# Fourteen of 96 dot products of a layer on VectorE, another gather schedule, and later loads of x, in the expert layer of a decoder step

**Profile.** One profiled execution on the slowest core, in us unless ns is written; L12 is line 12 of the kernel. 1 busy time (PEld: TensorE's weight loads), 2 busy tenths in 40 slices (PEclk: granted clock), 3 DMA queues, 4 the chain that ended last, 5 costly groups with the idle time before them and its releaser, 6 DMA issues.

```text
span 2031.1 us, 36343 instructions
## 1 busy us (share of the span) xinstructions
PE 1960.4 (97%) x13324; PEld 1783.0 (88%) x13324; DVE 1132.1 (56%) x2628; ACT 601.9 (30%) x1267; POOL 1134.2 (56%) x840
## 2 busy tenths in 40 slices
PE   9999999999999999999999998999999999999997
PEld 8965456798999999989999887989999999999997
DVE  5425564427997588144444443269984881444443
ACT  6634443252244444400000251522444444000001
POOL 6811111172899999933333360728999999433330
PEclk9999999999999999999999998999999999999999
DMA  7549998646999989999999733469999999999994
GB/s 265 181 157 363 352 355 341 229 163 188 363 362 360 339 317 316 349 406 398 389 382 398 260 114 114 167 185 352 363 363 346 318 316 344 401 395 390 376 395 173
DMA packets 163624, 626.70 MB, mean 309 GB/s; under 512 B 19869, under 2 KB 20613, under 8 KB 154041
## 3 DMA queue, kind: packets, MB, share of 16 engines
q1 hardware_dynamic: 92712, 335.37, 44.7%
q0 software_dynamic: 70288, 288.00, 38.6%
q10 hardware_dynamic: 512, 1.87, 0.3%
HBM read 582.85 MB, written 42.30 MB: 308 GB/s over the span
## 4 chain that ended last, share of the span: by engine, by line
PE 79%; DMA 13%; DVE 3%; issue 2%; ACT 2%; POOL 1%; SPq 0%; POOLq 0%; ACTq 0%; DVEq 0%
PE pa L434 43%; PE pa L645 23%; DMA raw<-in_units 13%; PE pb L434 12%; POOL split L1842 1%; DVE big L1648 1%; ACT big L1305 0%; DVE big L1386 0%; DVE top L1384 0%; DVE xl L1398 0%; POOL split L1850 0%; DVE halves L1648 0%; DVE big L1767 0%; DVE big L1763 0%; PE pb L761 0%
## 5 line engine op out<-in xcount | busy, mean ns | idle before, releaser
L434 PE MATMUL pa<-big,raw 128*128 128x168 f32 (+1 forms) x4736 | 756.1, 320 | 20.1 <-DMA raw<-in_units 17.1
L434 PEld LDWEIGHTS pa<-big,raw 128*128 128x128 f32 x4736 | 709.0, 191 | 56.5 <-issue 13.8
L645 PE MATMUL pa<-big,raw 128*128 (+1 forms) x4096 | 611.1, 309 | 13.2 <-DMA raw<-in_units 11.9
L645 PEld LDWEIGHTS pa<-big,raw 128*128 128x128 f32 x4096 | 585.3, 190 | 36.1 <-issue 32.6
L1570 DVE SCALAR_TENSOR_TENSOR scb<-big,scb 128x1024 f32<-128x1024 f32 x120 | 154.8, 1290 | 193.0 <-DMA big<-in_units,big 193.0
L1922 POOL DMA_INDIRECT big<-in_units,big x126 | 138.9, 1103 | 203.5 <-PE pa L645 117.7
L434 PE MATMUL pa<-xh,split 128*128 128x264 f32 x1184 | 219.3, 285 | 4.2 <-POOL split L1842 2.4
L1021 ACT CAST split<-raw 128x512 fp32r<-128x512 f32 x152 | 87.5, 617 | 411.2 <-DMA raw<-in_units 339.5
L1842 POOL TENSOR_TENSOR split<-raw,split 128x512 fp32r<-128x512 f32 x128 | 163.4, 1299 | 51.6 <-ACT split L1021 51.5
L434 PEld LDWEIGHTS pa<-xh,split 128*128 128x128 f32 x1184 | 183.7, 188 | 7.9 <-issue 4.9
L1930 POOL TENSOR_TENSOR big<-big,x_rows_sb 128x1024 f32<-128x1024 f32 x80 | 189.6, 2370 | 1.5
(11 more groups left out here) (288 smaller groups left out, 2081.4 us busy)
## 6 DMA issues: line engine op xcount, KB each, us to landing
raw<-in_units SPq DMA_DIRECT2D x636, 512.0 KB, 6.2
big<-in_state_in POOLq DMA_DIRECT2D x20, 1024.0 KB, 9.5
out_state_out<-big POOLq DMA_DIRECT2D x20, 1024.0 KB, 9.8
halves<-in_state_in POOLq DMA_DIRECT2D x12, 1024.0 KB, 8.5
out_state_out<-halves POOLq DMA_DIRECT2D x12, 1024.0 KB, 11.5
out_c_prompt<-big POOLq DMA_DIRECT2D x4, 1024.0 KB, 7.3
x_rows_sb<-x_rows POOLq DMA_DIRECT2D x8, 512.0 KB, 11.6
big<-in_skeys POOLq DMA_DIRECT2D x2, 1024.0 KB, 6.9
```

The lines of the kernel that those rows point to most:

```text
L434: return pe.matmul(out, lhs, rhs, start=start, stop=stop)
L645: ins = pe.matmul(y_bank(c), ring[:, i % RING, c * P:(c + 1) * P], row, start=first and c % 2 == 0, stop=last, skip_group_check=True)
```

**Timings so far.**

| | before |
|---|---|
| time, median of 3 runs (lowest to highest) | 2032.41 us (2029.95 to 2032.86) |
| profiled execution: its time, its span | 2033.2 us, 2031.1 us |
| PE busy | 1960.4 us (97%) |
| POOL busy; DVE busy; ACT busy | 1134.2 us (56%); 1132.1 us (56%); 601.9 us (30%) |
| chain that ended last, by engine | PE 79%, DMA 13%, DVE 3% |
| U and other streamed products, L434 PE pa<-big,raw x4736 | 756.1 us busy, 20.1 us idle before |
| V, L645 PE pa<-big,raw x4096 | 611.1 us busy, 13.2 us idle before |
| DVE L1570, product and sum over 128x1024 f32, x120 | 154.8 us, 1290 ns each |
| POOL L1930, row times x, x80 of three forms | 189.6 us, 2370 ns each |
| DMA | 626.70 MB, mean 309 GB/s |

**Computes.**

```python
q = (xt @ w_q).reshape(T, P_HEADS, 2, D_KEY // 2)
sc = jnp.einsum('thpc,hpnc->thpn', q, subkeys)
top_s, top_i = lax.top_k(sc, P_TOPK)                  # 16 of 128, for both halves of the key
...
best_s, best_pos = lax.top_k(cand, P_TOPK)            # 16 of 16 x 16
gate = jax.nn.softmax(best_s, axis=-1)
...
ub = jnp.take(u, ib, axis=0)
a = jax.nn.gelu(jnp.einsum('td,ted->te', xb, ub), approximate=False)
vb = jnp.take(v, ib, axis=0)
return jnp.einsum('te,ted->td', a * gb, vb)
```

**Patch.** Of the 96 dot products of a layer, 14 are made by VectorE in one instruction with an accumulated output: three (38, 40, 42) between the choice of experts and the wait for the exponentials, three (46, 48, 50) after the first two sets of gates are prepared, and eight (56, 60, ... 84) after the sets 5, 7, ... 19. GpSimd and ScalarE leave these out; who waits for a dot product counts on the engine that makes it. The pace is 54 gathers at unit 86 (52 before) and 100 at unit 128 (92 before), and all 192 at unit 246 as before. Of the six loads of x for the gathered rows (`x_sp`, 512 KB each) only the first is issued ahead of the gathers; each other one is issued at the fifth gather of the group before it, and one semaphore counts them all.

```diff
-PACE = [(9, 0), (SPREAD_AT, 52), (NK, 92), (246, 2 * STEPS)]
+PACE = [(9, 0), (SPREAD_AT, 54), (NK, 100), (246, 2 * STEPS)]
+DOTS_EARLY = (38, 40, 42)
+DOTS_MID = (46, 48, 50)
+DOTS_LATE = {5 + 2 * j: 56 + 4 * j for j in range(8)}
+DVE_DOTS = DOTS_EARLY + DOTS_MID + tuple(DOTS_LATE.values())
+def dots_of(kind, k):
+    n = sum(d <= k for d in DVE_DOTS)
+    return n if kind == "dve" else k + 1 - n
...
             def add_dot(k):
-                act.wait_ge(sem("row_times_x"), STEPS * L + k + 1)
+                if k in DVE_DOTS:
+                    return
+                done = dots_of("act", STEPS - 1) * L + dots_of("act", k)
+                act.wait_ge(sem("row_times_x"), done)
...
+                    if dots_of("dve", k):
+                        act.wait_ge(sem("dve_dotted"), len(DVE_DOTS) * L + dots_of("dve", k))
...
+        def dot(L, k):
+            dve.wait_ge(sem("x_spread"), 16 * (GS * L + k // TOPK + 1))
+            dve.wait_ge(row_landed[k % BUFFERS], rows_in(L, k))
+            b = row_bufs[k % BUFFERS]
+            V.scalar_tensor_tensor(b, b, 1.0, x_sp[k // TOPK], ALU.mult, ALU.mult,
+                                   accum_out=dots[:, k:k + 1]).then_inc(sem("dve_dotted"), 1)
...
             V.engine_nop().then_inc(sem("best_shifted"), 1)
+            for d in DOTS_EARLY:
+                dot(L, d)
             dve.wait_ge(sem("best_exp"), L + 1)
...
                 hot_i(s)
+            for d in DOTS_MID:
+                dot(L, d)
             dve.wait_ge(sem("ones_written"), L + 1)
...
                     hot_i(s + 2)
+                if s in DOTS_LATE:
+                    dot(L, DOTS_LATE[s])
...
-            for g in range(GS):
+            def spread_x(g):
                 pool.dma_start(x_sp[g], bass.AP(xr.tensor, xr.offset + (L * TS + 16 * g) * D,
-                                                [[0, PH], [D, 16], [1, D]])).then_inc(sem(f"x_spread_{g}"), 16)
+                                                [[0, PH], [D, 16], [1, D]])).then_inc(sem("x_spread"), 16)
+            spread_x(0)
...
+                if q < STEPS and q % TOPK == 4 and q // TOPK + 1 < GS:
+                    spread_x(q // TOPK + 1)
...
                     if BUFFERS <= q < STEPS + BUFFERS:
-                        pool.wait_ge(sem("dot_done"), STEPS * L + q - BUFFERS + 1)
+                        kind = "dve" if q - BUFFERS in DVE_DOTS else "act"
+                        pool.wait_ge(sem("dve_dotted" if kind == "dve" else "dot_done"),
+                                     dots_of(kind, STEPS - 1) * L + dots_of(kind, q - BUFFERS))
...
-                if 0 <= k < STEPS:
-                    if k % TOPK == 0:
-                        pool.wait_ge(sem(f"x_spread_{k // TOPK}"), 16 * (L + 1))
+                if 0 <= k < STEPS and k not in DVE_DOTS:
+                    if k % TOPK <= 1:
+                        pool.wait_ge(sem("x_spread"), 16 * (GS * L + k // TOPK + 1))
```

More of the change, by code:

```diff
@@ L1107, in add_dot @@
                     o = slice(k - TOPK + 1, k + 1)
-                    act.wait_ge(sem("dot_done"), STEPS * L + k + 1)
+                    act.wait_ge(sem("dot_done"), done)
+                    if dots_of("dve", k):
+                        act.wait_ge(sem("dve_dotted"), len(DVE_DOTS) * L + dots_of("dve", k))
                     nc.scalar.activation(dots_g[:, o], dots[:, o], ACT.Gelu).then_inc(sem("dots_gelu"), 1)
```

**Predicted.** V was taken as bound by the DMA, the gate stretch by TensorE, the gathers of U by GpSimd. 2 x (10.6 - 5.9) = 9.4 us was to take 2032.4 to 2023 us, between 2009 and 2034.

**After the run.** The edit cost 0.84% of the run time.

The changed kernel takes 2049.3 us (median of 3 runs, 2046.31 to 2050.9) against 2032.41 us: a ratio of 1.0084, with a 95% interval of 1.0061 to 1.0107. It is slower. The profiled execution has a span of 2047.5 us, 16.4 us more than before.

What follows compares the result with a forecast made beforehand.

Steps and rivals of the forecast that it cites:

- the first step that failed: Before the gates: a load of x costs 1.47 us; two rows and about two loads cost 5.9 us a layer.
- about two of the late loads: In the stretch before the gates: about two loads of x and two rows are added, 2.1 MB or 5.9 us.
- the predicted range: Whole kernel: a time between 2009 and 2034 us, around a forecast of 2023 us.
- The eight rows out of V: In V of each layer: eight rows move to U, 4.19 MB less, saving 10.6 us of DMA at 396 GB/s.
- The dots on VectorE: 14 dots a layer at about 1.29 us hide in VectorE's waits and take 33 us a layer off GpSimd.
- The rival: Slower case: no DMA room beside the gates, U pays 17.6 us against 10.6, time 2046 us; slower had chance 0.18.

**Why the prediction was wrong.**

**What happened.** The main cause of the slowdown is the late loads of x, four of which run before the gates in each layer: their source pattern, `[[0, 8], [D, 16], [1, D]]`, has a leading dimension of 8, and such a load goes through 8 ways of the DMA at a time instead of 16. Put ahead of the gathers again, with the rest of the change kept, the kernel took 2028.5 us instead of 2049.3; left where the change put them, with the same 16 rows read eight times but the 16 rows outermost, 2032.9 us; reading 128 adjacent rows of u instead, 2014.7 us; with 128 different rows of u in eight separate runs, 2047.4 us. In the trace of the first load of the first layer, which has its queue to itself, 8 packets were in flight for most of its 5.4 us, and never over 11; with 128 adjacent rows it was most often 16 or 17, and the load took 1.9 us. The packets of the late loads, which run among gathers, were not counted. The Trainium skill, "DMA: Bandwidth & Descriptors", section "Rules for kernel authors", states that an outermost dimension under 16, "e.g. a leading zero-stride broadcast of c copies", confines a DMA to at most that many engines; the packets in flight agree.

**How 1.5 us became 3 to 6.** The prediction charged a load of x by its bytes: 512 KB at 357 GB/s, 1.47 us. This price is the first step that failed, and the one that made the kernel slower; what the change would save in V is the second (below). Behind a load the DMA stayed full while its rate fell to about 250 GB/s; with 128 different rows in eight runs a gather near a load took 10.6 us to land and a unit of weights 7.3 us, with one run of 128 rows 7.4 and 6.0 us. That the units wait for the half of the DMA that carries the load would fit this, but is not shown: no record here names a DMA engine. TensorE, with four buffers of weights, ran dry: after one load it did 64 records in 15 us instead of 111, a loss of 6.4 us, the last 5 us of them at a granted clock of 0.50 (its level of 1.2 GHz) after it had stood still. The stretch before the gates grew by 16.1 and 16.4 us in the two layers.

**How many loads.** The prediction put about two of the late loads into that stretch; four were issued in it in each layer (in layer 0 at 512.7, 575.7, 637.7 and 691.5 us). With two rows more at 1.47 us each, (16.1 - 2.9) / 4 is 3.3 us a load, over twice what its bytes would take. The fifth ran beside the gates, where the sets took no longer than before.

**What the loads gave back.** The prediction took nothing for their old place, where six such loads delayed the first units: from 490 to 495 us TensorE did 15 records in the kernel before and 37 in the changed one. Up to the first gather 3.8 and 7.3 us were won in the two layers. With the loads moved and nothing else it was 2.6 and 6.8 us, a part of why that made the kernel before slower by only 0.73%. It is also most of what was won where the late loads read 128 adjacent rows: of the 21.0 us by which that profiled run, the fastest of its kernel, was shorter than the one before, 13.5 lie ahead of the first gathers. So its 2014.7 us lie in the predicted range mostly by a term that the prediction did not have.

**The eight rows out of V.** This is the second step that failed. The prediction gave them 10.6 us a layer; V became 1.1 and 4.4 us shorter. GpSimd did not reach the new pace: 93 gathers instead of 89 were issued when the last gates were applied, four rows, which at 396 GB/s are 5.3 us. V of layer 0 did move less, 120.49 MB instead of 122.79, but at 375 GB/s instead of 380, so that most of it was not won; why the rate fell stays open. The narrow loads alone do not explain it: with 128 adjacent rows in their place V was 1.0 us longer in layer 0 and 5.7 us shorter in layer 1 than before. Even with the loads ahead the new pace brought no difference that the runs can tell (0.9978 against 0.9999, with overlapping intervals).

**The dots on VectorE.** That they would hide was right: the 21 sets took 127.3 and 126.8 us, against 126.8 before, although a dot took 1.79 us on average and not the 1.29 that the prediction had. That hiding them would pay was not: alone, with the old pace and the loads ahead, they gave a ratio of 0.9999 (0.9977 to 1.0022).

**The rival.** The prediction's way to slower, 2046 us, came near the time by luck: it had U pay 17.6 us a layer for eight rows and four loads by their bytes, and V give back 10.6. Its four loads were right; but U paid its 16.1 and 16.4 us for two rows and four loads at over twice the price of their bytes, and V gave back 1.1 and 4.4.

**What to carry to other kernels.**

A transfer in a full DMA is not priced by its bytes alone: look at how many packets of it are in flight, and write the source so that its outermost dimension fills the 16 ways (16 rows outermost, or one run of 128, did so here; 8 did not). A full DMA share with a falling rate, and an engine that starves a few us later, was in these traces the sign of one slow transfer among the others; the packets in flight then tell whether it is a narrow one. Ahead of the busy stretch the same transfers cost less here (2028.5 against 2049.3 us). And where an experiment replaces an access pattern, see whether it changed more than the thing in question: reading other rows also made eight runs into one, and only two more patterns told the causes apart.

**What the runs showed of the hardware that was not expected.**

Reading 16 rows eight times was slower than reading 128 rows even over the full width: the median packet of such a load took 234 ns instead of 159 ns, and the kernel 2032.9 us instead of 2014.7; the rows of the two also lie in different tensors, so this is not settled. Such a load, though 16 wide, brought the fall of the rate in a full DMA too, in a milder form, with 20 records of TensorE instead of 37 in one slice of 5 us (PE, PEld, DVE, ACT, POOL with the number of records, granted clock of PE, DMA share, GB/s):

```profile
575.00:580.00 5.00, 5.00 (x37) 5.00 (x36) 4.76 (x8) 1.66 (x4) 4.71 (x4) 1.00 1.03 315
580.00:585.00 5.00, 2.81 (x20) 2.56 (x19) 4.83 (x6) 1.87 (x5) 4.82 (x3) 1.00 1.02 336
```

A product of two operands in SBUF on VectorE and one on GpSimd excluded each other here. A dot took 1.22 us when GpSimd did none, but the 28 of the changed kernel ranged from 1.21 to 3.59 us. Timeline of VectorE, then of GpSimd:

```profile
666.80 2.59 DVE L1494 SCALAR_TENSOR_TENSOR big<-big,x_rows_sb 128x1024 f32<-128x1024 f32 x1 [6.15 <-DMA big<-in_u_rows,big]
```

```profile
665.95 2.36 POOL L1968 TENSOR_TENSOR halves<-halves,x_rows_sb 128x1024 f32<-128x1024 f32 x1
```

GpSimd's product ended at 668.31 us, and the dot at 669.39, 1.08 us later: it ran when the other was over, and so did the other dots that were held up; GpSimd's products that began during a dot took up to 2.72 us, against 2.37 us in the median. The Trainium skill, "SBUF — State Buffer", section "Terms", calls the port pair that the two share exclusive and held for a full instruction, and the trace agrees. What this costs the kernel was not measured; beside the gates VectorE still waited for TensorE in most sets.
